# Expert loops with two copies of the raw weight buffers, one per block parity, and a weight load in every block

## The chip, the cores and the metric

The kernel runs on one core of one Trainium2 chip. The metric is device time in microseconds (us) for one launch. Before the change three runs took 3853.66, 3866.01 and 3870.32 us, so the median is 3866.01 us.

## What is computed

Two layers of a transformer-like backbone over 512 latent tokens and 256 context tokens, model width 1024, all in float32. Each layer is a token mixer (layer 0 retention, layer 1 latent attention) followed by a mixture of experts. The mixture is the part that matters here:

```python
eidx = top 8 of 64 experts for each token            # group-limited
flat = eidx.reshape(-1); order = argsort(flat)
gu = ragged_dot(h[tok], w_gu, sizes)                  # w_gu: 64 x 1024 x 512
g, u = split(gu, 2)
y = ragged_dot(silu(g) * u, w_down, sizes)            # w_down: 64 x 256 x 1024
routed[n] = sum over the 8 experts of w[n, k] * y[n, k]
```

Layer 0 routes 768 tokens (6144 rows in all), layer 1 routes 512 tokens (4096 rows). One expert's weights are 2 MB of gate/up and 1 MB of down.

## The kernel before

It runs stage after stage, each in a block of instruction streams written out by hand per engine: conditioning, norm, retention, output projection, then for layer 0 `route`, `experts`, `combine`, then the attention of layer 1 and its own `route`, `experts`, `combine`. The order on every engine is the program's order; semaphores tie the engines together.

`route` sorts the picked tokens by expert and gives each expert as many blocks of 128 rows as it needs, so an expert with more than 128 tokens has two blocks. It leaves in DRAM a table (for each slot of each block the row to fetch and the row to write) and for each block its expert. The number of block pairs is known only at run time (`last_pair`).

`experts` (line 1049) loops over the blocks in pairs; `i` is the pair, `j` the parity, `b = 2i + j`. For one block:

- SyncE (the DMA queue of SP) loads the expert's weights into the raw buffers: `raw_gu` in two halves `s` (the contraction dimension cut in two, 1 MB each), `raw_down` 1 MB. Before a load it waits until VectorE has read the buffer for the block before (`gu_ready[s]`, `down_ready`). `load_if_new` (line 1115) compares the block's expert with the expert of the block before: if it is a new one the DMA is issued, otherwise only the semaphore is raised and the data of the block before are read again. There is one copy of each raw buffer.
- GpSimd (POOL) gathers the block's rows with an indirect DMA (`gather`, line 1154, two row buffers) and scatters the result (`scatter`, line 1164, two buffers `y`). A scatter is issued only after the one before has landed (`y_out`), since the wait stands at the start of `scatter`.
- ScalarE (ACT) copies each raw half to a rounded tile `gu_hi` or `down_hi` (lines 1266, 1270), VectorE (DVE) subtracts it from the raw data to give `gu_lo`, `down_lo` (lines 1324, 1328). Both have two copies by parity. ACT and DVE also evict the turned rows, apply silu and the product, and ACT copies the result `y` (line 1290).
- TensorE (PE) does for each product three passes (hi x hi, hi x lo, lo x hi; lines 78 to 82).

The order in one step of the loop, for block `b`: ACT does xT of `b+2`, prodT of `b`, the down split of `b+1`, the first gate/up half of `b+2`, silu of `b+1` (line 1281), the second half of `b+2`, the copy of `y` of `b`. DVE has the same order. PE turns the rows of `b+2`, turns the product of `b`, multiplies gate/up of `b+1`, then down of `b`.

Of the kernel before, what the change touches and what calls it, by code (L numbers as in the profile page):

```python
# [37 lines left out]
FF = 256  # L38
# [1010 lines left out]
def experts(k, ident, layer, book, h_dram, y_dram):  # L1049
# [7 lines left out]
    K2 = FF // P  # L1057
    HK = KD // 2
    with ExitStack() as ctx:
        raw_gu = k.sb(ctx, "raw_gu", [P, 2, HK, 2 * FF])  # L1060
        raw_down = k.sb(ctx, "raw_down", [P, K2, D])
        gu_hi = k.sb(ctx, "gu_hi", [P, 2, KD, 2 * FF], F32R)
        gu_lo = k.sb(ctx, "gu_lo", [P, 2, KD, 2 * FF], F32R)
        down_hi = k.sb(ctx, "down_hi", [P, 2, K2, D], F32R)
        down_lo = k.sb(ctx, "down_lo", [P, 2, K2, D], F32R)
        expert = k.sb(ctx, "expert", [1, P], I32)
        table = k.sb(ctx, "table", [book.blocks, P, 2], U32)
        table_f = k.sb(ctx, "table_f", [book.blocks, 2, P])
        row_of = k.sb(ctx, "row_of", [P, 2, book.blocks], U32)
        from_row = k.sb(ctx, "from_row", [P, 2], U32)  # L1070
        to_row = k.sb(ctx, "to_row", [P, 2], U32)
# [4 lines left out]
        prod = k.sb(ctx, "prod", [P, FF])  # L1076
        prodT_hi = k.sb(ctx, "prodT_hi", [P, FF], F32R)
        prodT_lo = k.sb(ctx, "prodT_lo", [P, FF], F32R)
        y = k.sb(ctx, "y", [P, 2, D])
        bank = k.ps(ctx, "bank", [P, 8, NC])  # L1080
        turn_ps = bank[:, 0:2].rearrange("p b n -> p (b n)")
        gu_ps = [bank[:, 2], bank[:, 3]]
        small_ps = bank[:, 4, 0:FF]
        y_ps = bank[:, 6:8].rearrange("p b n -> p (b n)")
        gu_in = [k.sem("gu_in0"), k.sem("gu_in1")]
        down_in, expert_in = k.sem("down_in"), k.sem("expert_in")
        gu_hi_ready = [k.sem("gu_hi_ready0"), k.sem("gu_hi_ready1")]
        gu_ready = [k.sem("gu_ready0"), k.sem("gu_ready1")]
        down_hi_ready, down_ready = k.sem("down_hi_ready"), k.sem("down_ready")
        table_in, table_f_ready, table_turned, row_of_ready = (k.sem(x) for x in ("table_in", "table_f_ready", "table_turned", "row_of_ready"))  # L1090
# [3 lines left out]
        passed, cleared = k.sem("passed"), k.sem("cleared")  # L1094
# [5 lines left out]
        gu_w = a["exp_w_gu"][layer].rearrange("e (s k p) n -> e s p k n", s=2, p=P)  # L1100
        down_w = a["exp_w_down"][layer].rearrange("e (k p) n -> e p k n", p=P)
# [3 lines left out]
        def last_pair(eng):  # L1105
            return eng.value_load(book.last_pair[0:1, 0:1], min_val=1, max_val=book.blocks // 2 - 1)

        @block.sync
        def _(sp):
            last = last_pair(sp)  # L1110

            def expert_of(b):
                return sp.value_load(expert[0:1, bass.ds(b, 1)], min_val=0, max_val=E - 1)

            def load_if_new(e, before, dst, src, arrived):

                with sp.If(e > before):
                    sp.dma_start(dst, src.rearrange("o p k n -> p (o k) n")).then_inc(arrived, 16)
                with sp.If(e <= before):
                    sp.sem_inc(arrived, 16)  # L1120

            def load_gate_up(b, e, before):
                for s in range(2):
                    sp.wait_ge(gu_ready[s], b)
                    sp.sem_inc(passed, 1)
                    load_if_new(e, before, raw_gu[:, s], gu_w[bass.ds(e, 1), s], gu_in[s])

            def load_down(b, e, before):
                sp.wait_ge(down_ready, b)
                sp.sem_inc(passed, 1)  # L1130
                load_if_new(e, before, raw_down[:], down_w[bass.ds(e, 1)], down_in)

            sp.dma_start(expert[:], book.expert_dram.rearrange("b o -> o b")).then_inc(expert_in, 16)
            sp.dma_start(table[:], book.table_dram.rearrange("(b p) o -> b p o", p=P)).then_inc(table_in, 16)
            sp.wait_ge(expert_in, 16)
            e0, e1 = expert_of(0), expert_of(1)
            for s in range(2):
                sp.dma_start(raw_gu[:, s], gu_w[bass.ds(e0, 1), s].rearrange("o p k n -> p (o k) n")).then_inc(gu_in[s], 16)
            sp.dma_start(raw_down[:], down_w[bass.ds(e0, 1)].rearrange("o p k n -> p (o k) n")).then_inc(down_in, 16)
            load_gate_up(1, e1, e0)  # L1140
            with sp.Fori(0, last) as i:
                e = [expert_of(2 * i + n) for n in range(4)]
                for j in range(2):
                    b = 2 * i + j
                    load_down(b + 1, e[j + 1], e[j])
                    load_gate_up(b + 2, e[j + 2], e[j + 1])
            load_down(2 * last + 1, expert_of(2 * last + 1), expert_of(2 * last))

        @block.gpsimd
        def _(pool):  # L1150
# [107 lines left out]
        @block.scalar  # L1258
        def _(act):
            last = last_pair(act)  # L1260
            act.sem_inc(y_ready, 1)

            def split_gate_up(i, j, s):
                b = 2 * i + j
                act.wait_ge(gu_in[s], 16 * (b + 1))
                act.activation(gu_hi[:, j, s * HK:(s + 1) * HK], raw_gu[:, s], ACT.Copy).then_inc(gu_hi_ready[s], 1)  # L1266

            def split_down(i, j):
                act.wait_ge(down_in, 16 * (2 * i + j + 1))
                act.activation(down_hi[:, j], raw_down[:], ACT.Copy).then_inc(down_hi_ready, 1)  # L1270
# [24 lines left out]
            copy_xT(0, 1, wait=False)  # L1295
            split_down(0, 0)
            silu(0, 0)
            split_gate_up(0, 1, 0)
            split_gate_up(0, 1, 1)
            with act.Fori(0, last) as i:  # L1300
                for j in range(2):
                    copy_xT(i + 1, j)
                    copy_prodT(i, j)
                    split_down(i + j, 1 - j)
                    split_gate_up(i + 1, j, 0)
                    silu(i + j, 1 - j)
                    split_gate_up(i + 1, j, 1)
                    copy_y(i, j)
            copy_prodT(last, 0)
            split_down(last, 1)  # L1310
            silu(last, 1)
            copy_y(last, 0)
            copy_prodT(last, 1)
            copy_y(last, 1)

        @block.vector
        def _(dve):
            last = last_pair(dve)

            def split_gate_up(i, j, s):  # L1320
                b = 2 * i + j
                at = slice(s * HK, (s + 1) * HK)
                dve.wait_ge(gu_hi_ready[s], b + 1)
                dve.tensor_tensor(gu_lo[:, j, at], raw_gu[:, s], gu_hi[:, j, at].bitcast(F32), ALU.subtract).then_inc(gu_ready[s], 1)  # L1324

            def split_down(i, j):
                dve.wait_ge(down_hi_ready, 2 * i + j + 1)
                dve.tensor_tensor(down_lo[:, j], raw_down[:], down_hi[:, j].bitcast(F32), ALU.subtract).then_inc(down_ready, 1)  # L1328

            def copy_xT(i, j):  # L1330
                dve.wait_ge(xT_hi_ready, 2 * i + j + 1)
# [11 lines left out]
            dve.tensor_copy(table_f[:].rearrange("b o p -> b p o"), table[:]).then_inc(table_f_ready, 1)  # L1343
# [737 lines left out]
```

## Time and profile before

| | before |
|---|---|
| median of three runs | 3866.01 us |
| span of the profiled execution (first to last instruction; the page gives no other time of it) | 3859.7 us |
| TensorE matmul, share of the span | 80% |
| VectorE | 53% |
| ScalarE | 43% |
| GpSimd | 21% |
| mean DMA rate over the span | 177 GB/s |
| expert loop of layer 0, about | 1327 to 2252 us |
| expert loop of layer 1, about | 2962 to 3797 us |
| 1 MB loads of raw_gu, of raw_down, whole program | 256, 128 |

A share is an average over stages that have different limits. The two expert loops are 1760 of the 3860 us. DMA share means the mean busy share of the core's 16 DMA engines; GB/s is what they moved. An entry "idle before, releaser" says how long an engine stood idle ahead of a group of instructions and what ended the idle time.

### The profile page before, as it was taken

To read this page: it belongs to the slowest core of one execution; us is meant where nothing else is said; L and a number is where in the kernel's file an instruction comes from. 1 tells how busy PE (TensorE), PEld (TensorE's weight loads), DVE (VectorE), ACT (ScalarE), POOL (GpSimd) and SP (SyncE) were. 2 spreads that over 40 slices of the span, in tenths; PEclk is the share of its full clock that TensorE was granted. 3 is DMA by queue.
4 is the path that set the end of the run, shared out by engine and by line. 5 is a ranking of instruction groups with operands and counts; after the bars stand their busy time and mean duration, and the time that the engine had idled before them with its cause. 6 is when DMAs were issued, how large, how long until landed. Compare 5 with 4: busy or idle time off the path is not lost. (4 is left out here: it accounts for less than half of the span.)

```text
span 3859.7 us, 45060 instructions
## 1 busy us (share of the span) xinstructions
PE 3097.4 (80%) x15207; PEld 2326.7 (60%) x15207; DVE 2056.7 (53%) x2149; ACT 1659.6 (43%) x1764; POOL 803.8 (21%) x754
## 2 busy tenths in 40 slices
PE   7779999999797589888888824878875988888882
PEld 2279797969486367666676613434363766666661
DVE  6542313141334467767776774332234777766776
ACT  5432222222211167666776611123221666666661
POOL 0000000000000524333443300033104433333330
PEclk9989999999897899999999966978878999999996
DMA  9731111211233287788768862100032878888885
GB/s 317 255 101 54 50 56 39 66 39 34 82 131 108 69 289 247 268 303 300 273 243 284 312 286 73 47 5 0 0 130 83 289 270 301 301 305 295 274 291 229
DMA packets 303819, 684.89 MB, mean 177 GB/s; under 512 B 36246, under 2 KB 73832, under 8 KB 300008
## 3 DMA queue, kind: packets, MB, share of 16 engines
q1 hardware_dynamic: 255516, 591.09, 44.3%
q0 software_dynamic: 44032, 84.06, 5.9%
q10 hardware_dynamic: 4176, 8.39, 0.6%
q8 instruction: 71, 1.16, 0.1%
q14 instruction: 24, 0.20, 0.0%
HBM read 660.99 MB, written 89.52 MB: 194 GB/s over the span
## 5 line engine op out<-in xcount | busy, mean ns | idle before, releaser
L1324 DVE TENSOR_TENSOR gu_lo<-raw_gu,gu_hi 128x2048 fp32r<-128x2048 f32 x288 | 659.4, 2290 | 406.9 <-ACT gu_hi L1266 406.7
L1266 ACT ACTIVATE gu_hi<-raw_gu 128x2048 fp32r<-128x2048 f32 x288 | 551.6, 1916 | 538.8 <-DMA raw_gu<-in_exp_w_gu 538.2
L80 PE MATMUL bank<-gu_hi,xT_hi 128*128 128x512 f32 x1152 | 501.6, 435 | 163.0 <-DVE gu_lo L1324 162.7
L81 PE MATMUL bank<-gu_lo,xT_hi 128*128 128x512 f32 x1152 | 476.2, 413 | 0.0
L82 PE MATMUL bank<-gu_hi,xT_lo 128*128 128x512 f32 x1152 | 476.1, 413 | 0.0
L80 PE MATMUL bank<-w_hi,hT_hi 128*128 128x256 f32 x1536 | 437.4, 285 | 15.5 <-issue 8.3
L82 PE MATMUL bank<-w_hi,hT_lo 128*128 128x256 f32 x1536 | 433.1, 282 | 0.0
L81 PE MATMUL bank<-w_lo,hT_hi 128*128 128x256 f32 x1536 | 430.0, 280 | 0.0
L80 PEld LDWEIGHTS bank<-gu_hi,xT_hi 128*128 128x128 f32 x1152 | 229.4, 199 | 255.2 <-DVE gu_lo L1324 212.2
L1328 DVE TENSOR_TENSOR down_lo<-raw_down,down_hi 128x2048 fp32r<-128x2048 f32 x144 | 330.0, 2292 | 70.2 <-ACT down_hi L1270 61.1
L1161 POOL DMA_INDIRECT rows<-h,from_row x144 | 309.8, 2151 | 122.5 <-POOL from_row L1158 121.6
L1173 POOL DMA_INDIRECT y<-y,to_row x144 | 213.1, 1480 | 584.4 <-ACT y L1290 564.3
L80 PEld LDWEIGHTS bank<-w_hi,hT_hi 128*128 128x128 f32 x1536 | 291.6, 190 | 17.1 <-issue 9.5
L1270 ACT ACTIVATE down_hi<-raw_down 128x2048 fp32r<-128x2048 f32 x144 | 276.6, 1921 | 43.4 <-DMA raw_down<-in_exp_w_down 42.5
L81 PEld LDWEIGHTS bank<-w_lo,hT_hi 128*128 128x128 f32 x1536 | 291.8, 190 | 0.0
L82 PEld LDWEIGHTS bank<-w_hi,hT_lo 128*128 128x128 f32 x1536 | 291.0, 189 | 0.0
L870 POOL MEMSET nowhere<- 128x224 uint32 (+1 forms) x2 | 0.5, 271 | 1348.4 <-POOLq L192 1348.4
L82 PEld LDWEIGHTS bank<-gu_hi,xT_lo 128*128 128x128 f32 x1152 | 231.0, 200 | 55.5
L81 PEld LDWEIGHTS bank<-gu_lo,xT_hi 128*128 128x128 f32 x1152 | 231.4, 201 | 44.0
L80 PE MATMUL bank<-down_hi,prodT_hi 128*128 128x512 f32 x576 | 228.1, 396 | 3.4 <-DVE prodT_lo L1340 3.4
L82 PE MATMUL bank<-down_hi,prodT_lo 128*128 128x512 f32 x576 | 227.4, 395 | 0.0
L81 PE MATMUL bank<-down_lo,prodT_hi 128*128 128x512 f32 x576 | 227.2, 395 | 0.0
(270 smaller groups left out, 5004.5 us busy)
## 6 DMA issues: line engine op xcount, KB each, us to landing
raw_gu<-in_exp_w_gu SPq DMA_DIRECT2D x256, 1024.0 KB, 7.3
raw_down<-in_exp_w_down SPq DMA_DIRECT2D x128, 1024.0 KB, 7.0
ring<-in_ada_w SPq DMA_DIRECT2D x24, 2048.0 KB, 10.7
picked<-y SPq DMA_DIRECT2D x20, 2048.0 KB, 15.2
w<-in_ret_w_in SPq DMA_DIRECT2D x32, 1024.0 KB, 5.8
raw_wo<-in_ret_w_o SPq DMA_DIRECT2D x8, 1024.0 KB, 5.2
raw_oT<-oT SPq DMA_DIRECT2D x4, 1536.0 KB, 8.0
h<-h SPq DMA_DIRECT2D x10, 512.0 KB, 2.6
```

The lines of the kernel that those rows point to most:

```text
L80: pe.matmul(out, hi, w_hi, start=first, stop=False)
L81: pe.matmul(out, hi, w_lo, start=False, stop=False)
L82: return pe.matmul(out, lo, w_hi, start=False, stop=final)
L870: pool.memset(nowhere[:], NOWHERE).then_inc(made, 1)
L1161: pool.indirect_dma_start(rows[:, j], None, h_dram, bass.IndirectOffsetOnAxis(ap=from_row[:, j:j + 1], axis=0), bounds_check=h_dram.shape[ ...
L1173: pool.indirect_dma_start(y_dram, bass.IndirectOffsetOnAxis(ap=to_row[:, j:j + 1], axis=0), y[:, j], None, bounds_check=book.picks - 1, oo ...
L1266: act.activation(gu_hi[:, j, s * HK:(s + 1) * HK], raw_gu[:, s], ACT.Copy).then_inc(gu_hi_ready[s], 1)
L1270: act.activation(down_hi[:, j], raw_down[:], ACT.Copy).then_inc(down_hi_ready, 1)
L1324: dve.tensor_tensor(gu_lo[:, j, at], raw_gu[:, s], gu_hi[:, j, at].bitcast(F32), ALU.subtract).then_inc(gu_ready[s], 1)
L1328: dve.tensor_tensor(down_lo[:, j], raw_down[:], down_hi[:, j].bitcast(F32), ALU.subtract).then_inc(down_ready, 1)
```

## The change

The raw buffers get a leading parity dimension, with one semaphore per copy. The comparison of experts is gone: every block issues its three loads. A load waits for the release of its copy, that is for the block two earlier (`2i + j - 1` releases of a counter that rises once per block). The loads of blocks 0 and 1 are issued without a wait. In each step SP now goes gate/up half 0, half 1, down of one block, where it was down of `b+1`, then gate/up of `b+2`. The tables `table` and `table_f` no longer have memory of their own: they are laid over `y`, whose contents start later.

```diff
-        raw_gu = k.sb(ctx, "raw_gu", [P, 2, HK, 2 * FF])
-        raw_down = k.sb(ctx, "raw_down", [P, K2, D])
+        raw_gu = k.sb(ctx, "raw_gu", [P, 2, 2, HK, 2 * FF])
+        raw_down = k.sb(ctx, "raw_down", [P, 2, K2, D])
...
-        table = k.sb(ctx, "table", [book.blocks, P, 2], U32)
-        table_f = k.sb(ctx, "table_f", [book.blocks, 2, P])
+        y = k.sb(ctx, "y", [P, 2, D])
+        table = y[0:book.blocks, 0, 0:2 * P].bitcast(U32).rearrange("b (p o) -> b p o", o=2)
+        table_f = y[0:book.blocks, 1, 0:2 * P].rearrange("b (o p) -> b o p", o=2)
...
-            def load_if_new(e, before, dst, src, arrived):
-
-                with sp.If(e > before):
-                    sp.dma_start(dst, src.rearrange("o p k n -> p (o k) n")).then_inc(arrived, 16)
-                with sp.If(e <= before):
-                    sp.sem_inc(arrived, 16)
...
+            def load_gate_up(i, j, e, first=False):
                 for s in range(2):
+                    if not first:
+                        sp.wait_ge(gu_ready[s], 2 * i + j - 1)
+                        sp.sem_inc(passed, 1)
+                    sp.dma_start(raw_gu[:, j, s], gu_w[bass.ds(e, 1), s].rearrange("o p k n -> p (o k) n")).then_inc(gu_in[j][s], 16)
+
+            def load_down(i, j, e, first=False):
+                if not first:
+                    sp.wait_ge(down_ready, 2 * i + j - 1)
                     sp.sem_inc(passed, 1)
+                sp.dma_start(raw_down[:, j], down_w[bass.ds(e, 1)].rearrange("o p k n -> p (o k) n")).then_inc(down_in[j], 16)
...
+            for j in range(2):
+                e = expert_of(j)
+                load_gate_up(0, j, e, first=True)
+                load_down(0, j, e, first=True)
+            with sp.Fori(1, last + 1) as i:
                 for j in range(2):
+                    e = expert_of(2 * i + j)
+                    load_gate_up(i, j, e)
+                    load_down(i, j, e)
...
-                b = 2 * i + j
-                act.wait_ge(gu_in[s], 16 * (b + 1))
-                act.activation(gu_hi[:, j, s * HK:(s + 1) * HK], raw_gu[:, s], ACT.Copy).then_inc(gu_hi_ready[s], 1)
+                act.wait_ge(gu_in[j][s], 16 * (i + 1))
+                act.activation(gu_hi[:, j, s * HK:(s + 1) * HK], raw_gu[:, j, s], ACT.Copy).then_inc(gu_hi_ready[s], 1)
```

The down split and the two subtractions of DVE change in the same way (`raw_down[:, j]`, `raw_gu[:, j, s]`).

## Rows read from the trace of the kernel before

**Rows 1.** The page: span, and its costliest groups (busy, mean, idle before, releaser)

```profile
span 3859.7 us, 45060 instructions
...
L1324 DVE TENSOR_TENSOR gu_lo<-raw_gu,gu_hi 128x2048 fp32r<-128x2048 f32 x288 | 659.4, 2290 | 406.9 <-ACT gu_hi L1266 406.7
L1266 ACT ACTIVATE gu_hi<-raw_gu 128x2048 fp32r<-128x2048 f32 x288 | 551.6, 1916 | 538.8 <-DMA raw_gu<-in_exp_w_gu 538.2
L80 PE MATMUL bank<-gu_hi,xT_hi 128*128 128x512 f32 x1152 | 501.6, 435 | 163.0 <-DVE gu_lo L1324 162.7
```

**Rows 2.** Stages: both loops (window, length, busy, clock, DMA share, GB/s)

```profile
1327.00:2252.00 925.00, 775.90 (x3498) 614.94 (x3498) 656.49 (x458) 611.19 (x532) 347.32 (x305) 0.95 0.78 272
2962.00:3797.00 835.00, 696.94 (x3130) 546.72 (x3130) 587.54 (x409) 547.70 (x476) 296.00 (x272) 0.96 0.82 281
```

**Rows 3.** Order of time, layer 1: one turn of the second gate/up half

```profile
3404.02 5.37 SPq L1118 DMA_DIRECT2D raw_gu<-in_exp_w_gu  x2
...
3406.38 2.29 DVE L1324 TENSOR_TENSOR gu_lo<-raw_gu,gu_hi 128x2048 fp32r<-128x2048 f32 x1 [2.37 <-ACT gu_hi L1266]
...
3417.40 1.92 ACT L1266 ACTIVATE gu_hi<-raw_gu 128x2048 fp32r<-128x2048 f32 x1 [3.80 <-DMA raw_gu<-in_exp_w_gu]
...
3419.35 2.29 DVE L1324 TENSOR_TENSOR gu_lo<-raw_gu,gu_hi 128x2048 fp32r<-128x2048 f32 x1 [3.36 <-ACT gu_hi L1266]
...
3421.70 0.79 PE L80 MATMUL bank<-gu_hi,xT_hi 128*128 128x512 f32 x1 [2.41 <-DVE gu_lo L1324]
```

**Rows 4.** Queue of SP: its waits in the loop of layer 0

```profile
SPq L1125 <- DVE gu_lo L1324: 435.5, 147, 8.3
```

**Rows 5.** Lines 1281 and 1118, layer 0 then layer 1: count, durations, first and last start

```profile
L1281 ACT ACTIVATE act_g<-bank x76: 357/366/395, 1350.7 to 2239.1; 128x256 f32<-128x256 f32 x76
...
L1118 SPq DMA_DIRECT2D raw_down<-in_exp_w_down x63: 372/373/387, 1350.2 to 2218.8; - x63
...
DMA to landing us min/median/max: 4.8/7.1/10.3
...
L1281 ACT ACTIVATE act_g<-bank x68: 354/364/392, 2985.1 to 3784.1; 128x256 f32<-128x256 f32 x68
...
L1118 SPq DMA_DIRECT2D raw_down<-in_exp_w_down x63: 372/373/377, 2983.5 to 3764.4; - x63
```

**Rows 6.** Stages: conditioning, start of a loop, middle of a loop, combine

```profile
10.00:90.00 80.00, 63.67 (x261) 21.80 (x262) 58.27 (x22) 43.91 (x13) 0.00 (x0) 1.00 0.95 338
1329.00:1339.00 10.00, 1.55 (x7) 1.55 (x8) 2.50 (x3) 3.82 (x2) 2.48 (x4) 0.50 0.97 352
...
1700.00:1800.00 100.00, 82.38 (x377) 64.58 (x375) 71.30 (x49) 64.92 (x57) 36.77 (x33) 0.97 0.89 314
...
2275.00:2295.00 20.00, 0.00 (x0) 0.00 (x0) 19.23 (x17) 0.00 (x0) 0.00 (x0) 0.50 1.01 431
```

**Rows 7.** Order of time on ACT, layer 0, around a block without loads

```profile
1510.46 0.39 ACT L1281 ACTIVATE act_g<-bank 128x256 f32<-128x256 f32 x1 [0.17 <-PE bank L82]
...
1519.82 0.39 ACT L1281 ACTIVATE act_g<-bank 128x256 f32<-128x256 f32 x1
```

**Rows 8.** Order of time on POOL, and lines 1173 and 1161

```profile
3408.14 1.43 POOL L1173 DMA_INDIRECT y<-y,to_row  x1 [3.98 <-ACT y L1290]
...
3416.12 0.18 POOL L1169 COPY to_row<-row_of 128x1 uint32 x1 [2.62 <-DMA y<-y,to_row]
3421.11 1.44 POOL L1173 DMA_INDIRECT y<-y,to_row  x1 [4.81 <-ACT y L1290]
...
3792.57 0.18 POOL L1169 COPY to_row<-row_of 128x1 uint32 x1 [2.83 <-DMA y<-y,to_row]
...
3794.04 0.97 POOL L1173 DMA_INDIRECT y<-y,to_row  x1 [1.28 <-issue]
...
DMA to landing us min/median/max: 2.1/7.3/9.2
...
L1161 POOL DMA_INDIRECT rows<-h,from_row x144: 1021/2856/3134, 1330.3 to 3751.5; - x144
```

More of the change, by code:

```diff
@@ L1078, in experts @@
         prodT_lo = k.sb(ctx, "prodT_lo", [P, FF], F32R)
-        y = k.sb(ctx, "y", [P, 2, D])
         bank = k.ps(ctx, "bank", [P, 8, NC])
@@ L1084, in experts @@
         y_ps = bank[:, 6:8].rearrange("p b n -> p (b n)")
-        gu_in = [k.sem("gu_in0"), k.sem("gu_in1")]
-        down_in, expert_in = k.sem("down_in"), k.sem("expert_in")
+        gu_in = [[k.sem(f"gu_in{j}{s}") for s in range(2)] for j in range(2)]
+        down_in, expert_in = [k.sem("down_in0"), k.sem("down_in1")], k.sem("expert_in")
         gu_hi_ready = [k.sem("gu_hi_ready0"), k.sem("gu_hi_ready1")]
@@ L1113, in expert_of @@
                 return sp.value_load(expert[0:1, bass.ds(b, 1)], min_val=0, max_val=E - 1)
-            def load_if_new(e, before, dst, src, arrived):
-                with sp.If(e > before):
-                    sp.dma_start(dst, src.rearrange("o p k n -> p (o k) n")).then_inc(arrived, 16)
-                with sp.If(e <= before):
-                    sp.sem_inc(arrived, 16)
-            def load_gate_up(b, e, before):
-                for s in range(2):
-                    sp.wait_ge(gu_ready[s], b)
-                    sp.sem_inc(passed, 1)
-                    load_if_new(e, before, raw_gu[:, s], gu_w[bass.ds(e, 1), s], gu_in[s])
@@ L1128, in load_down @@
[L1128 to L1131, printed above, removed]
+            def load_gate_up(i, j, e, first=False):
+                for s in range(2):
+                    if not first:
+                        sp.wait_ge(gu_ready[s], 2 * i + j - 1)
+                        sp.sem_inc(passed, 1)
+                    sp.dma_start(raw_gu[:, j, s], gu_w[bass.ds(e, 1), s].rearrange("o p k n -> p (o k) n")).then_inc(gu_in[j][s], 16)
@@ L1133, in _ @@
+            def load_down(i, j, e, first=False):
+                if not first:
+                    sp.wait_ge(down_ready, 2 * i + j - 1)
+                    sp.sem_inc(passed, 1)
+                sp.dma_start(raw_down[:, j], down_w[bass.ds(e, 1)].rearrange("o p k n -> p (o k) n")).then_inc(down_in[j], 16)
             sp.dma_start(expert[:], book.expert_dram.rearrange("b o -> o b")).then_inc(expert_in, 16)
-            sp.dma_start(table[:], book.table_dram.rearrange("(b p) o -> b p o", p=P)).then_inc(table_in, 16)
+            sp.dma_start(table, book.table_dram.rearrange("(b p) o -> b p o", p=P)).then_inc(table_in, 16)
@@ L1135, in _ @@
             sp.wait_ge(expert_in, 16)
[L1136 to L1142, printed above, removed]
+            for j in range(2):
+                e = expert_of(j)
+                load_gate_up(0, j, e, first=True)
+                load_down(0, j, e, first=True)
@@ L1143, in _ @@
+            with sp.Fori(1, last + 1) as i:
                 for j in range(2):
-                    b = 2 * i + j
-                    load_down(b + 1, e[j + 1], e[j])
-                    load_gate_up(b + 2, e[j + 2], e[j + 1])
-            load_down(2 * last + 1, expert_of(2 * last + 1), expert_of(2 * last))
+                    e = expert_of(2 * i + j)
+                    load_gate_up(i, j, e)
+                    load_down(i, j, e)
         @block.gpsimd
@@ L1263, in split_gate_up @@
             def split_gate_up(i, j, s):
-                b = 2 * i + j
-                act.wait_ge(gu_in[s], 16 * (b + 1))
-                act.activation(gu_hi[:, j, s * HK:(s + 1) * HK], raw_gu[:, s], ACT.Copy).then_inc(gu_hi_ready[s], 1)
+                act.wait_ge(gu_in[j][s], 16 * (i + 1))
+                act.activation(gu_hi[:, j, s * HK:(s + 1) * HK], raw_gu[:, j, s], ACT.Copy).then_inc(gu_hi_ready[s], 1)
             def split_down(i, j):
-                act.wait_ge(down_in, 16 * (2 * i + j + 1))
-                act.activation(down_hi[:, j], raw_down[:], ACT.Copy).then_inc(down_hi_ready, 1)
+                act.wait_ge(down_in[j], 16 * (i + 1))
+                act.activation(down_hi[:, j], raw_down[:, j], ACT.Copy).then_inc(down_hi_ready, 1)
             def copy_xT(i, j, wait=True):
@@ L1323, in split_gate_up @@
                 dve.wait_ge(gu_hi_ready[s], b + 1)
-                dve.tensor_tensor(gu_lo[:, j, at], raw_gu[:, s], gu_hi[:, j, at].bitcast(F32), ALU.subtract).then_inc(gu_ready[s], 1)
+                dve.tensor_tensor(gu_lo[:, j, at], raw_gu[:, j, s], gu_hi[:, j, at].bitcast(F32), ALU.subtract).then_inc(gu_ready[s], 1)
             def split_down(i, j):
                 dve.wait_ge(down_hi_ready, 2 * i + j + 1)
-                dve.tensor_tensor(down_lo[:, j], raw_down[:], down_hi[:, j].bitcast(F32), ALU.subtract).then_inc(down_ready, 1)
+                dve.tensor_tensor(down_lo[:, j], raw_down[:, j], down_hi[:, j].bitcast(F32), ALU.subtract).then_inc(down_ready, 1)
             def copy_xT(i, j):
@@ L1342, in _ @@
             dve.wait_ge(table_in, 16)
-            dve.tensor_copy(table_f[:].rearrange("b o p -> b p o"), table[:]).then_inc(table_f_ready, 1)
+            dve.tensor_copy(table_f.rearrange("b o p -> b p o"), table).then_inc(table_f_ready, 1)
             dve.wait_ge(table_turned, 1)
```

## The prediction

> **What bounds the kernel now.** I read the page first, for its costliest groups. The two that lead the list belong to the expert loops, and the idle time ahead of them says who is late: ACT stood 538 us ahead of the gate/up copies, nearly all of it until a DMA of raw_gu had landed; DVE stood 407 us behind ACT, and PE 163 us behind DVE [rows 1]. This is one queue of waits, not three: the weight load is late, and everybody behind it passes the wait on. Then I cut out the two loops as stages. They take 925 and 835 us, 1760 together; in them no engine is full (ACT 611 of 925 us, DVE 656 of 925), and the DMA engines are busy 0.78 and 0.82 of the time at 272 and 281 GB/s [rows 2]. So neither the engines nor the transfers are at their limit: the loads come late because they are issued late.
>
> The order of time shows why. DVE reads the second raw half at 3406.38 and is done 2.29 later, at 3408.67. Only then can SP issue the load of the next one (the second of two issues that end at 3404.02 + 5.37 = 3409.39). ACT starts on it at 3417.40, DVE at 3419.35, done at 3421.64, and PE starts at 3421.70 [rows 3]. From release to release this is 3421.64 - 3408.67 = 12.97 us: load about 8.7, ACT and DVE about 4.3, nothing else in between. One buffer goes round, and load and use of it never overlap. SP itself waited 435 us in the loop of layer 0 for DVE to release a half [rows 4]. The mean block takes (2239.1 - 1350.7) / 75 = 11.85 us in layer 0 and (3784.1 - 2985.1) / 67 = 11.93 us in layer 1; 142 intervals, 1687 us [rows 5].
>
> **The change, part by part.** *Second copies.* The release of a half now allows the load for two blocks on, so the ring of load, copy and subtract has two turns in which to close. Its 12.97 us would allow a block every 6.5 us; it leaves the path. What is late next is either the engines or the bytes.
>
> *The engines.* A stretch in which no load was on the way shows what they need: 1510.46 to 1519.82, 9.36 us from silu to silu [rows 7]. ACT's and DVE's busy times per block agree that they are below that (547.7 / 68 = 8.1 and 587.5 / 68 = 8.6 us [rows 2]). If nothing else bound, 142 x (11.88 - 9.36) = 358 us would go.
>
> *The bytes.* There are 76 and 68 blocks [rows 5], and in each loop 63 + 1 loads of raw_down (the one more is the load ahead of the loop). So 12 and 4 blocks reused their expert's weights, and now load them: 16 x 3 x 1024 KB = 50.3 MB more. The loops move now 272 x 925 = 251.6 MB and 281 x 835 = 234.6 MB [rows 2]; after the change 251.6 + 37.7 = 289.3 and 234.6 + 12.6 = 247.2, together 536.5 MB, or 3.8 and 3.6 MB per block. At 9.36 us per block that would ask for 390 to 405 GB/s.
>
> What rate can the 16 engines give here? The expert loads are made of the 2 KB and 4 KB pieces of a weight row. The nearest long stretch with a full queue and 2 KB pieces is conditioning: 338 GB/s at share 0.95 over 80 us. The first 10 us of the expert loop, with three loads queued, gave 352 at 0.97. The best 100 us of the loop as it is gave 314 at 0.89. Combine reads 431, but pieces of 16 KB without gather or scatter beside it [rows 6]. At 338 the bytes need 3.8 MB / 338 = 11.3 and 10.8 us per block, above the 9.36 of the engines: the loops become bound by transfer, and the queue stays filled, since of the six raw halves and downs at most one or two are being read (4.3 us of 22) while the others are on their way. I take 338: it is the longest stretch with a queue that never empties, and 272 / 0.78 = 349 and 281 / 0.82 = 343 per full share [rows 2] give 331 and 326 at 0.95, 338 at 0.97 to 0.98. The ends: 352 from above; from below 322, which is 346 per full share at 0.93.
>
> The tail has no loads in it. The last raw_down is issued at 2218.8 and 3764.4 and lands 7.1 us later [rows 5], 26 us before each loop's end at 2252 and 3797. I keep 26 for each.
>
> Sum for layer 0: 289.3 MB / 338 = 856, and 26: 882 us for 925, saves 43. Layer 1: 247.2 / 338 = 731, and 26: 757 for 835, saves 78. Together 121 us. At 352: 1524 + 52 = 1576, saves 184. At 322: 1666 + 52 = 1718, saves 42. Of the transfer time the reloads alone are 50.3 MB / 338 = 149 us.
>
> *The rest.* SP loses a comparison and two branches per load. It had waited 435 us already, so its own instructions hide behind its waits; if that cover goes, three issues of 0.37 us per block of 11 are still far from a bound [rows 4, 5]. The new order (gate/up, then down, of one block) is the order in which DVE releases them, so no issue stands behind a later release. The loads of blocks 0 and 1 queue up six deep at the start; those of block 0 go first, and the gathers share the engines with three more loads: between 0 and about 9 us lost, as 3 MB take 9 us at 338, against the loads of block 1 that come earlier by about as much. I take zero. Placing the tables over `y` moves no work: the first `y` is written after a whole block, many us after the tables were read. The same instructions run on ACT, DVE and PE.
>
> The sum is made in the profiled execution, span 3859.7 [rows 1], which is 6.3 below the median 3866.0. Carried to the median: 3866 - 121 = 3745.
>
> A rule that bears on the rate: combine's 431 GB/s shows that this core alone reads memory at more than any rate assumed above [rows 6]. The Trainium skill, DMA: Bandwidth & Descriptors, section "Where 436 GB/s comes from", has transfers between device memory and SBUF bound at about 358 GB/s per core; the trace disagrees, with 431. By that rule the two loops could not go below 536.5 / 358 + 52 = 1551 us, an estimate that saves 209.
>
> **The rivals.**
>
> *A: the scatter becomes the ring that closes last.* A scatter waits for the landing of the one before. Now from issue to landing it is 3416.12 - 3408.14 = 7.98 us, and at least 3794.04 - 3792.57 = 1.47 us pass from there to the next issue when its data are ready: 9.45, hidden today because POOL then waits 4.8 us for ACT [rows 8]. With the load queue always full its landing could go from the median 7.3 to the present maximum 9.2, and the ring to 11.35 us per block: 142 x 11.35 = 1612 for 1687, saves 75: 3791. For it: the landing is already long for a quarter of a megabyte, and an indirect issue takes 2.86 us in the loop but 1.02 at its quiet start [rows 8], so that DVE, now busier, costs it more. Against: the queue is at 0.8 already, so much of the worst case is in the median. [...]
>
> *B: the engines deliver less than a filled queue promises, and the reloads cost more than the overlap gives.* This is the case on the other side. Gather, scatter and loads mix on the same 16 DMA engines, and the 0.8 share may be what that mixture allows rather than an empty queue. The point of decision is the rate at which 536.5 MB fit in 1760 - 52 = 1708 us: 314 GB/s, exactly the loop's best 100 us now. At 300: 1788 + 52 = 1840, 80 us more: 3946. For it: 314 is the best that a long stretch of the loop shows. Against: SP's 435 us of waiting show that the queue was short of work, and 352 is reached over 10 us [rows 4, 6].
>
> *C: the rate settles at 311 to 318* and gain and reloads cancel: about 3866.
>
> *D: the transfers do better than 352.* At 352 / 0.97 = 363 GB/s, a full share, the loops take 1478 + 52 = 1530, saves 230: 3636. Conditioning with its full queue at 338 speaks against it.
>
> **How the numbers follow.** The likeliest, rates of 322 to 352 with the loads as the bound: 0.61, at 3745 (3682 to 3824). A: 0.20, at 3791. D: 0.04. C: 0.06. B: 0.09. The range 3690 to 3825 holds the first and A, and leaves out D, C and B. About 0.5% (19 us) can be told from no change: faster 0.61 + 0.20 + 0.04 = 0.85, same 0.06, slower 0.09.
>
> **What would show it.** Right: ACT's idle ahead of the gate/up copies falls from 538 us but does not vanish, and is still put down to DMA; DMA share in both loops 0.94 or more at 325 to 350 GB/s; layer 1 gains more than layer 0; 144 loads of raw_down, 288 of raw_gu; SP still waits for DVE; the landing of a raw load grows from 7 to about 14 us, as four to five are queued. A would show as POOL waiting for the scatter's landing and ACT's copy of y waiting for POOL, at a DMA share under 0.9. B would show as a high share at under 314 GB/s. What would make the prediction wrong is the rate: each 1 GB/s is 536.5 / 338 / 338 = 4.7 us.

## The result and the profile after

Four runs of the changed kernel took 3628.35 to 3639.01 us, median 3630.48, beside a median of 3868.16 for the kernel before in the same series: ratio 0.939, 95% interval 0.9367 to 0.9413. That is 238 us less where 121 were forecast, and below the range. The direction and the mechanism were read rightly, the size was not.

The page of the changed kernel, the lines that answer to [rows 1] (group; busy, mean ns; idle before, releaser), and two that have moved up the list:

```profile
span 3630.1 us, 43794 instructions
...
L1315 DVE TENSOR_TENSOR gu_lo<-raw_gu,gu_hi 128x2048 fp32r<-128x2048 f32 x288 | 659.9, 2292 | 197.6 <-ACT gu_hi L1257 195.4
L1257 ACT ACTIVATE gu_hi<-raw_gu 128x2048 fp32r<-128x2048 f32 x288 | 551.6, 1916 | 338.7 <-DMA raw_gu<-in_exp_w_gu 338.3
L80 PE MATMUL bank<-gu_hi,xT_hi 128*128 128x512 f32 x1152 | 473.4, 411 | 23.6 <-DVE gu_lo L1315 23.0
...
L1165 POOL DMA_INDIRECT y<-y,to_row x144 | 177.8, 1235 | 235.3 <-ACT y L1281 135.9
L1161 POOL COPY to_row<-row_of 128x1 uint32 (+1 forms) x144 | 130.8, 909 | 412.9 <-DMA y<-y,to_row 412.8
...
raw_gu<-in_exp_w_gu SPq DMA_DIRECT2D x288, 1024.0 KB, 15.9
raw_down<-in_exp_w_down SPq DMA_DIRECT2D x144, 1024.0 KB, 15.8
```

The wait of ACT for the loads is down from 538 to 338 us, PE's wait behind DVE from 163 to 24. There are 288 and 144 loads instead of 256 and 128, and a load now lands 15.9 us after its issue instead of 7.3: it stands behind several others. The busy times of these two groups of ACT and DVE are the same to a microsecond.

The stages (window, length, busy of PE, PEld, DVE, ACT and POOL, clock, DMA share, GB/s): both loops, as in [rows 2], then the middle of each, then the same piece of conditioning as in [rows 6]:

```profile
1327.00:2139.00 812.00, 737.40 (x3498) 592.81 (x3498) 659.60 (x458) 611.47 (x532) 397.24 (x304) 0.99 0.98 357
2841.00:3566.00 725.00, 666.59 (x3130) 533.51 (x3130) 590.09 (x410) 547.33 (x476) 334.85 (x273) 0.98 0.96 341
1400.00:2000.00 600.00, 556.02 (x2653) 446.23 (x2652) 497.97 (x345) 462.45 (x404) 313.01 (x230) 1.00 1.00 366
3000.00:3500.00 500.00, 465.01 (x2195) 370.21 (x2194) 412.71 (x287) 382.74 (x333) 246.96 (x190) 1.00 0.99 349
10.00:90.00 80.00, 62.29 (x257) 21.37 (x258) 57.87 (x22) 44.49 (x13) 0.00 (x0) 1.00 0.95 337
```

The loops went from 925 and 835 to 812 and 725 us: 113 and 110 of the 230 us by which the span is shorter. In the middle of the loops the DMA engines are busy all the time now, and they move 366 and 349 GB/s. Line 1272 (silu) gives the pace:

```profile
L1272 ACT ACTIVATE act_g<-bank x76: 353/364/387, 1350.5 to 2126.0; 128x256 f32<-128x256 f32 x76
...
L1272 ACT ACTIVATE act_g<-bank x68: 357/364/387, 2865.0 to 3555.1; 128x256 f32<-128x256 f32 x68
```

(2126.0 - 1350.5) / 75 = 10.34 and (3555.1 - 2865.0) / 67 = 10.30 us per block, where it was 11.85 and 11.93 [rows 5]. The pace isn't even within a loop. In order of time on ACT, near the start of layer 0 and some 20 blocks on:

```profile
1371.79 0.39 ACT L1272 ACTIVATE act_g<-bank 128x256 f32<-128x256 f32 x1 [0.77 <-PE bank L82]
1381.14 0.39 ACT L1272 ACTIVATE act_g<-bank 128x256 f32<-128x256 f32 x1 [0.74 <-PE bank L82]
...
1595.59 0.37 ACT L1272 ACTIVATE act_g<-bank 128x256 f32<-128x256 f32 x1
1606.66 0.36 ACT L1272 ACTIVATE act_g<-bank 128x256 f32<-128x256 f32 x1
```

The intervals from the second block to the eighth are 9.34 or 9.35 us, and silu waits for PE: the pace of the engines, as in [rows 7]. Later blocks are up to 12 us apart (11.07 in the lines shown), and ACT's waits for loads lie there. That the six loads issued at once at the start give a lead that is used up over some eight blocks fits this, but was argued and not tried by itself. The granted clock of TensorE rose too, from 0.95 and 0.96 in the two loops to 0.99 and 0.98. It doesn't set the pace: silu waited for PE in 27 of 144 blocks, 37 us in all.

### The profile page after: what moved, and what is told of

Same layout as the page of the kernel before. It is cut to its first block and busy times, and to the rows that moved or that the text cites. A ratio compares the mean times of both kernels' runs of the same rounds, so it can differ in the third digit from the quotient of the medians.

```text
span 3630.1 us, 43794 instructions
## 1 busy us (share of the span) xinstructions
PE 3020.1 (83%) x15207; PEld 2288.0 (63%) x15207; DVE 2062.6 (57%) x2149; ACT 1659.4 (46%) x1764; POOL 892.3 (25%) x754
## 5 line engine op out<-in xcount | busy, mean ns | idle before, releaser
L80 PE MATMUL bank<-gu_hi,xT_hi 128*128 128x512 f32 x1152 | 473.4, 411 | 23.6 <-DVE gu_lo L1315 23.0
L82 PE MATMUL bank<-gu_hi,xT_lo 128*128 128x512 f32 x1152 | 456.5, 396 | 0.0
L81 PE MATMUL bank<-gu_lo,xT_hi 128*128 128x512 f32 x1152 | 455.6, 396 | 0.0
L1153 POOL DMA_INDIRECT rows<-h,from_row x144 | 285.7, 1984 | 122.5 <-POOL from_row L1150 122.5
L80 PEld LDWEIGHTS bank<-w_hi,hT_hi 128*128 128x128 f32 x1536 | 292.3, 190 | 17.9 <-issue 10.3
L80 PEld LDWEIGHTS bank<-gu_hi,xT_hi 128*128 128x128 f32 x1152 | 218.4, 190 | 87.5 <-DVE gu_lo L1315 45.0
L82 PEld LDWEIGHTS bank<-gu_hi,xT_lo 128*128 128x128 f32 x1152 | 218.0, 189 | 50.5
L81 PEld LDWEIGHTS bank<-gu_lo,xT_hi 128*128 128x128 f32 x1152 | 218.6, 190 | 42.3
L1165 POOL DMA_INDIRECT y<-y,to_row x144 | 177.8, 1235 | 235.3 <-ACT y L1281 135.9
L1161 POOL COPY to_row<-row_of 128x1 uint32 (+1 forms) x144 | 130.8, 909 | 412.9 <-DMA y<-y,to_row 412.8
L565 DVE TENSOR_TENSOR w_lo<-w,w_hi 128x2048 fp32r<-128x2048 f32 x28 | 64.1, 2293 | 288.6 <-ACT w_hi L483 288.6
## 6 DMA issues: line engine op xcount, KB each, us to landing
raw_gu<-in_exp_w_gu SPq DMA_DIRECT2D x288, 1024.0 KB, 15.9
ring<-in_ada_w SPq DMA_DIRECT2D x24, 2048.0 KB, 10.5
```

The source lines that it names most:

```text
L80: pe.matmul(out, hi, w_hi, start=first, stop=False)
L81: pe.matmul(out, hi, w_lo, start=False, stop=False)
L82: return pe.matmul(out, lo, w_hi, start=False, stop=final)
L565: dve.tensor_tensor(w_lo[:, slot], raw[:, slot], w_hi[:, slot].bitcast(F32), ALU.subtract).then_inc(w_ready, 2)
L1153: pool.indirect_dma_start(rows[:, j], None, h_dram, bass.IndirectOffsetOnAxis(ap=from_row[:, j:j + 1], axis=0), bounds_check=h_dram.shape[ ...
L1161: pool.tensor_copy(to_row[:, j:j + 1], row_of[:, 1, bass.ds(b, 1)]).then_inc(to_ready, 1)
```

## The experiments

Theory 1: the two copies open the ring of load, copy and subtract, and then a filled DMA queue sets the pace; only its rate was forecast too low. The rivals: theory 2, the ring of the scatter sets the pace (A of the prediction; a ring is a chain of waits that leads from one use of a buffer to its next); B of the prediction; and, on the rate, that it hangs on the size of the pieces, the place of the weights, or the number of queues. Ratios are to the kernel before on the same chip, since its median moved between 3842 and 3869 us from series to series. The changed kernel itself was run again unchanged (e0_after_again).

> The changed kernel once more, unchanged, beside the next three on the same chip, so that half a per cent between them can be read. Both theories: ratio to the kernel before 0.939 to 0.944.

Measured: 3630.22 us, ratio 0.9391 (0.9378 to 0.9404).

**The costing half alone: single copies, every block loads (e1_single_reload).**

```diff
-                with sp.If(e > before):
-                    sp.dma_start(dst, ...).then_inc(arrived, 16)
-                with sp.If(e <= before):
-                    sp.sem_inc(arrived, 16)
+                sp.dma_start(dst, ...).then_inc(arrived, 16)
```

> The kernel before with single raw buffers, but every block loads: the half of the change that costs. Theory 1: the ring of load, copy and subtract closes in 12 to 13 us for every block; the 16 blocks that reused weights gained some 2 to 3 us each, which is lost: 30 to 50 us slower than before, about 3905, DMA share about 0.83 in the loops. Rival B of the prediction (the mixture of transfers caps the rate at what it was): the reloads cost 50.3 MB / 277 = 180 us, about 4050.

Measured: ratio 1.0042 (1.0022 to 1.0062), 16 us, half of what theory 1 expected. B falls: it asked for 180 us. 50.3 MB more cost little while the ring is the bound, since the DMA engines had room: their share in the middle of layer 0 was 0.79 before (1400 to 2000) and is 0.90 here. The middle of its loop of layer 0:

```profile
1400.00:2100.00 700.00, 585.94 (x2665) 461.41 (x2664) 501.03 (x348) 466.85 (x406) 263.73 (x232) 0.97 0.90 317
```

**The other half alone: two copies, no reload (e2_no_reload).**

```diff
+                with sp.If(e > before):
+                    sp.dma_start(dst, ...).then_inc(arrived, 16)
+                with sp.If(e <= before):
+                    sp.sem_inc(arrived, 16)
```

> The changed kernel with both copies, but blocks whose expert is that of the block before issue no load (the split then reads what the copy held, so the products of these 16 blocks are of other weights). Theory 1 (bytes): 3.31 and 3.45 MB per block at the measured 367 and 353 GB/s are 9.0 and 9.8 us; with the 9.4 us of the engines as the floor, about 9.6 and 10.0 per block, so 65 us less than the changed kernel, about 3565, DMA share in layer 0 about 0.92. Theory 2 (ring of the scatter): the bytes of the loads do not matter, 3615 to 3630.

The kernel leaves out the loads of the 16 blocks, so their products are of other weights. Measured: 3564.31 us, ratio 0.9268 (0.923 to 0.9306). The copies alone are worth 7.3%, the reloads then take back 1.2 points of it: 47 us of 3846, give or take some 17 by the two intervals. So the same 16 reloads cost 16 us before the queue is full and 47 after. Theory 1 had 65 us; theory 2 had at most 15.

**One part alone: a second copy of gate/up only (e6_gu_only).**

```diff
-        raw_down = k.sb(ctx, "raw_down", [P, 2, K2, D])
+        raw_down = k.sb(ctx, "raw_down", [P, K2, D])
...
+                    load_gate_up(i + 1, j, e[j + 2])
+                    load_down(2 * i + j + 1, e[j + 1])
```

> The changed kernel with a second copy of raw_gu alone; raw_down has one copy, its load waits for the block before, and every block loads. Which buffer was the late one? In the kernel before ACT waited 538 us for gate/up and 43 us for down. If only gate/up mattered this gives all of the gain, 3630. If the queue's depth matters, the down load now stands behind two to four queued halves (7 to 11 us) and with the copy and subtraction (4.3 us) closes its own ring in 11 to 15 us: 11.3 us per block, about 3770.

Measured: ratio 0.973 (0.9691 to 0.977), less than half of the gain. Its groups of the copies and the landing of the down load:

```profile
L1258 ACT ACTIVATE gu_hi<-raw_gu 128x2048 fp32r<-128x2048 f32 x288 | 548.1, 1904 | 65.0 <-DMA raw_gu<-in_exp_w_gu 65.0
...
  DMA raw_down<-in_exp_w_down: 411.5, 140
...
DMA to landing us min/median/max: 4.7/6.8/11.3
```

The wait moved from gate/up to down (43 us in the kernel before, 411 here; the 65 us left for gate/up are the starts of the two loops): 6.8 us of landing and 4.2 of copy and subtraction make 11.0, and this kernel runs at 11.2 and 11.1 us per block. The ring of the scatter was close here too: GpSimd waited 701.5 us for landings, and 69 of 144 scatters went out at once after one. But in 72 others the scatter waited for ACT's y, and in the loop of layer 0 PE waited for gathered rows once, while ACT waited for the down load in nearly every block. A buffer that seldom shows in the list of waits can be the next ring.

**Is it the ring of the scatter? Two scatters in flight (e3_two_scatters).**

```diff
-                    pool.wait_ge(y_out, 16 * b)
+                    pool.wait_ge(y_out[j], 16 * i)
```

> The changed kernel with one thing more: a scatter waits for the landing of the scatter two blocks back (one semaphore per parity) instead of the one before, so two can be in flight. In the trace of the changed kernel the scatter went out at once after the landing of the one before in 93 of 142 cases, while the DMA share was 0.98 to 1.0, so both are candidates for what sets 10.3 us per block. Theory 1 (the bytes on a full queue set the pace): no change from the changed kernel, 3620 to 3640 us, DMA share still 0.98. Theory 2 (rival A of the prediction, the ring of the scatter sets the pace): the pace goes to the 9.4 us that the first ten blocks of each loop show, 142 x 0.9 = 130 us less, about 3500; with both limits close together something between, 3570.

Measured: 3627.23 us, ratio 0.9426 (0.9387 to 0.9464), an interval that overlaps that of the changed kernel. GpSimd's idle time only changed its name, from the landing of the scatter (412.8 us) to the result of ACT, and the middles of the loops are those of the changed kernel:

```profile
  ACT y L1282: 601.3, 137
...
1400.00:2100.00 700.00, 651.54 (x3096) 522.75 (x3095) 581.18 (x404) 540.02 (x471) 370.58 (x270) 1.00 1.01 368
3000.00:3500.00 500.00, 468.99 (x2209) 371.94 (x2208) 414.18 (x289) 384.85 (x336) 265.18 (x192) 1.00 0.98 350
```

So theory 2 isn't what bounds the changed kernel. It was close behind: line 1165 of the changed kernel, the scatter, went out in 93 cases as soon as the index copy after the landing of the one before was done (idle before it, times; then the landing):

```profile
  POOL to_row L1161: 89.3, 93
...
DMA to landing us min/median/max: 2.1/7.8/9.5
```

**What sets the rate? Shorter pieces (e7_down_2k)**: `raw_down` in two loads, by halves of its columns.

```diff
+                for h in range(2):
+                    at = slice(h * NC, (h + 1) * NC)
+                    sp.dma_start(raw_down[:, j, :, at], down_w[..., at]...).then_inc(down_in[j], 16)
```

> The changed kernel with the same bytes in smaller pieces: each down load is issued as two, one per half of the columns, so its pieces are 2 KB where they were 4 KB. Theory 1a (the time a DMA engine spends on its pieces sets the pace, and longer pieces are cheaper per byte): in the changed kernel's trace a 2 KB piece takes about 92 ns, a 4 KB piece about 176; 256 pieces of 176 become 512 of 92 over 16 engines, 0.13 us per block more, 18 us in all, ratio to the changed kernel 1.005. Theory 1b (the bytes alone count, whatever the pieces): 1.000.

Measured: 3641.56 us, ratio 0.9414 (0.9397 to 0.9431), 1.0024 of the changed kernel in the same series, half of what theory 1a expected; the two intervals overlap, so a loss of a quarter of a per cent is likely and not certain. Its middles:

```profile
1400.00:2100.00 700.00, 649.59 (x3092) 520.65 (x3091) 580.74 (x403) 539.43 (x469) 346.45 (x269) 1.00 1.01 366
3000.00:3500.00 500.00, 465.63 (x2188) 367.72 (x2187) 411.12 (x285) 381.99 (x332) 238.62 (x189) 1.00 0.99 347
```

All weight pieces are 2 KB here, as in conditioning, and the rate is 366 and 347 at shares of 1.01 and 0.99, 362 and 351 per full share; conditioning has 338 / 0.95 = 356.

**Longer pieces (e4_wide)**: partition `p` holds four adjacent rows of a gate/up half and two of down; TensorE turns the activations by strided reads, so each sum runs over the same products in another order.

```diff
-        gu_w = ...rearrange("e (s k p) n -> e s p k n", s=2, p=P)
-        down_w = ...rearrange("e (k p) n -> e p k n", p=P)
+        gu_w = ...rearrange("e (s p k) n -> e s p k n", s=2, p=P)
+        down_w = ...rearrange("e (p k) n -> e p k n", p=P)
...
+                    half = rows[:, j, kk // HK * HK * P:(kk // HK + 1) * HK * P].rearrange("p (m k) -> p k m", k=HK)
+                    mm = pe.transpose(turn_ps[:, kk * P:(kk + 1) * P], half[:, kk % HK], ident[:])
```

> The changed kernel with the same bytes in longer pieces: partition p holds four adjacent rows of a gate/up half and two adjacent rows of down, so that every piece of a load is 8 KB (the rows of the activations are turned with the same permutation, by strided reads of TensorE). Theory 1a: combine's 16 KB pieces ran at 417 GB/s per full share, 2 KB at 352 to 365; 8 KB should give 390 to 410, or 9.3 to 9.8 us per block, at the floor of the engines of 9.4: 142 x 0.6 to 0.8, 85 to 115 us less than the changed kernel, ratio to before about 0.915, and the DMA share falls under 0.97. Theory 1b (bytes at some fixed rate near 360): no change.

Measured: 3711.42 us, ratio 0.9595 (0.958 to 0.9611): slower than the changed kernel by 81 us, where 100 less were expected. A miss, and the most telling run. The loads were early: ACT's wait for them fell from 338 to 62 us, and the DMA share fell to 0.92. In the order of time on GpSimd and PE, layer 0:

```profile
1502.21 1.03 POOL L1165 DMA_INDIRECT y<-y,to_row  x1 [0.96 <-PE bank L1198]
...
1510.65 1.11 POOL L1161 COPY to_row<-row_of 128x1 uint32 x1 [5.32 <-DMA y<-y,to_row]
1512.73 1.03 POOL L1165 DMA_INDIRECT y<-y,to_row  x1 [0.96 <-POOL to_row L1161]
...
1523.93 1.03 POOL L1165 DMA_INDIRECT y<-y,to_row  x1 [0.96 <-POOL to_row L1161]
```

```profile
1513.29 1.98 PE L1198 MATMUL bank<-ident,rows 128*128 128x128 f32 x8 [3.37 <-DMA rows<-h,from_row]
...
DMA to landing us min/median/max: 2.1/8.5/11.4
```

The scatters go out 10.5 and 11.2 us apart, each as soon as the one before is down, as 121 of the 144 do; their landing rose from 7.8 us (median of the changed kernel) to 8.5, at most 11.4. The gather of the next rows stands behind that wait on GpSimd's queue, comes late, and PE waits for rows. The blocks take 11.05 and 10.66 us. This is rival A, near the 11.35 us that it was priced at, in a kernel where the loads are no longer the bound.

**Both (e5_wide_two_scatters)**: e4_wide with the edit of e3_two_scatters.

> The longer pieces (8 KB) together with two scatters in flight. With the longer pieces alone ACT never waited for a load, and the blocks ran at 9.4 us with a stall of 4 to 8 us every few blocks, in which PE waited for gathered rows and GpSimd for the landing of a scatter (623 us in all). Theory 3: with 8 KB pieces ahead of each of their own pieces gather and scatter land later, and the ring of the scatter, which holds the gather behind it on GpSimd's queue, sets the pace (rival A of the prediction). Taking that ring away then gives the pace of the engines: 142 x 9.4 = 1335 and some 75 us of ends, 127 less than the changed kernel: about 3505, ratio to before 0.906. If instead the landing of the gathers alone is what stalls PE, this is no faster than the longer pieces alone, 3700.

Measured: 3563.66 us, ratio 0.9272 (0.9256 to 0.9287), the fastest that leaves no work out, 1.3% below the changed kernel; the 8 KB pieces that cost 81 us alone are a gain once the ring is open. PE's wait for gathered rows fell from 174 to 49 us, although a gather now lands 10.3 us after its issue (median; 8.0 in e4_wide): it was the wait ahead of the gather that held PE. It isn't the 0.906 expected: its blocks take (2097.1 - 1355.7) / 75 = 9.9 us and 9.8 in layer 1. In layer 0 the queue is full again, at a higher rate; in layer 1 it is nearly so:

```profile
1400.00:2000.00 600.00, 583.90 (x2786) 485.00 (x2785) 524.01 (x364) 485.81 (x424) 335.23 (x243) 1.00 1.00 385
3000.00:3500.00 500.00, 489.76 (x2307) 400.13 (x2305) 432.50 (x301) 401.39 (x351) 267.55 (x194) 1.00 0.94 354
```

**Between the two: gate/up in 4 KB pieces, with one scatter in flight (e10_gu_4k) and with two (e11_gu_4k_two_scatters).** The same rearrangement with pairs of rows.

> The changed kernel with gate/up in 4 KB pieces, as down has already (a partition holds pairs of adjacent rows). Theory 1a: a DMA engine needs 32 + 16 pieces of about 173 ns and 9 of 164 ns per block, 9.8 us where it needed 10.3: 142 x 0.4 = 55 us less, ratio 0.925, if the ring of the scatter stays out of the way. Theory 3: pieces twice as long ahead of each piece of the scatter make its ring longer too, and the gain is smaller or gone: 0.935 to 0.95.

> Gate/up in 4 KB pieces and two scatters in flight. Theory 3: the ring of the scatter is gone and the shorter engine time shows in full: ratio 0.925 or below. If the pieces do not matter: 0.939.

Measured: 0.9432 (0.9405 to 0.9459) and 0.9338 (0.9322 to 0.9355). With one scatter in flight the gain is gone, with two it shows, but smaller than expected. The ranks are as theory 3 says: with one scatter in flight, longer pieces give 0.939, 0.943 and 0.960, with two 0.943, 0.934 and 0.927 (gate/up in 2, 4 and 8 KB). The gain with two was overrated.

**Is what is left bytes? (e14_wide_two_scatters_no_reload)**: e5_wide_two_scatters with the edit of e2_no_reload.

> 8 KB pieces, two scatters in flight, and no load for a block whose expert is that of the block before (the 16 blocks' products are of other weights). If what is left above the 9.4 us of the engines in the kernel with 8 KB pieces and two scatters (10.0 us per block, ratio 0.927) is bytes, this comes to 9.4 to 9.6: 142 x 0.45 = 65 us less, ratio 0.910. If something else holds it, 0.925.

Measured: 3526.66 us, ratio 0.9175 (0.9156 to 0.9193): 37 us less, of 65 expected. The blocks of e5_wide_two_scatters took some 66 us more than 9.4 each, so a little over half of that were bytes. What is left, 9.5 us per block in layer 0, is TensorE's own pace; it is busy 597 of 600 us there:

```profile
1400.00:2000.00 600.00, 597.46 (x2905) 502.71 (x2904) 544.94 (x381) 510.22 (x443) 260.63 (x253) 1.00 0.90 345
```

In layer 1, at 9.7, it was not traced further.

**Place of the weights (e9_swap_weights)**: each layer's experts load the other's weights.

```diff
-        gu_w = a["exp_w_gu"][layer]...
+        gu_w = a["exp_w_gu"][1 - layer]...
```

> The changed kernel in which each layer's experts load the other layer's expert weights (the products are of other weights; sizes, counts and order are the same). In the changed kernel the loop of layer 0 moved 368 GB/s in its middle and that of layer 1 350 at about the same share. If the place of the weights in memory sets it, the two rates change places. If it is the mix (layer 0 has more gathered and scattered rows per block, in 4 KB pieces), they stay: 368 and 350.

Measured: a single execution, 3606.12 us; 367 GB/s from 1400 to 2000 and 355 from 3000 to 3500. The rates did not change places. The counts were not quite the same as expected: with other products in layer 0, layer 1 routed its tokens to 66 blocks instead of 68, so the time can't be compared, only the rates.

**Number of queues (e12_down_on_act_queue)**: ScalarE issues the down loads after its copy of y.

```diff
+            def load_down(b, j):
+                act.wait_ge(down_ready, b - 1)
+                ...
+                act.dma_start(raw_down[:, j], down_w[bass.ds(e, 1)]...).then_inc(down_in[j], 16)
```

> The changed kernel in which ScalarE's queue issues the down loads (a block and a half ahead, after the copy of y), and SP's queue only gate/up. The same bytes and pieces, over two queues of the 16 DMA engines. Theory 4 (a DMA engine does better with pieces from several queues side by side, which is why layer 0, with more gathered and scattered rows per block, ran at 366 GB/s and layer 1 at 349): the rate of layer 1 rises to 360 or more and the time falls by 30 us, ratio 0.931. Theory 1a (only the number and size of pieces count): the rates stay 366 and 349, ratio 0.939, or worse by what ScalarE's issues cost, 0.4 to 2 us per block if they hold it up.

Measured: ratio 0.9502 (0.9486 to 0.9518); 363 and 348 GB/s. Theory 4 falls; with the issues on ACT the kernel is 1.2% slower than the changed one. PE's wait behind DVE's subtraction rose from 23 to 102 us; why was not traced. The same edit went on top of the longer pieces and two scatters (e13_wide_two_scatters_act_queue).

> 8 KB pieces, two scatters in flight, and the down loads on ScalarE's queue: candidate for the fastest. Theory 4: below the 0.927 of the same without ScalarE's queue. Theory 1a: 0.927 or above.

Measured: 0.9347 (0.9326 to 0.9367), above 0.9272.

**The longer pieces alone on the kernel before (e8_before_wide).**

> The kernel before (single copies, reuse of weights kept) with the longer pieces alone. The ring of load, copy and subtract sets its pace. A 1 MB load needs 1.05 / 350 = 3.0 us of engine time with the short pieces and 2.6 with the long ones; of a load of 8.7 us with two or three others in the queue that takes about 1 us per block: 100 to 140 us less, ratio about 0.967. If the landing is latency and not transfer: under 40 us less.

Measured: ratio 0.9797 (0.9781 to 0.9812), 79 us less; (2198.2 - 1349.3) / 75 = 11.3 us per block instead of 11.85. The direction was right, the size too large (100 to 140). The median landing of a gate/up half only fell from 7.3 to 7.1 us, so the way in which the half microsecond per block is gained stays open. The piece size that cost 81 us beside two copies and a single scatter gives 79 beside single copies: there the scatter has time, and waited for ACT's y in 140 of 144 cases.

## Why the prediction was wrong, point by point

*The ring of the one raw buffer bounds the kernel: right.* Opening it for gate/up alone gave 2.7%, for both 6.1% (7.3% without the reloads), and the wait moved as the ring says.

*The reloads are bytes and nothing else: right for the filled queue, not for the tail (below).* They cost 16 us while the ring bounds, 47 once the queue does. B, 80 us slower, and C, no change, fell with the result; 314 GB/s was what the ring let through (317 in e1_single_reload, at a share of 0.90), and no limit of the mixture, which goes at 366.

*The loops become bound by transfer, the engines' floor of 9.36 stays below: right.* The share is 0.98 and 0.96, the early blocks run at 9.35. The row for the floor was misread, though: between 1510.46 and 1519.82 loads were on the way, and ACT waited 0.56 us for a half of gate/up and 0.73 for the down weights.

```profile
1509.99 0.37 SPq L1118 DMA_DIRECT2D raw_down<-in_exp_w_down  x1
...
1516.16 1.92 ACT L1270 ACTIVATE down_hi<-raw_down 128x2048 fp32r<-128x2048 f32 x1 [0.73 <-DMA raw_down<-in_exp_w_down]
```

That 9.36 is still the engines' pace was luck, or slack that hid these waits; the changed kernel shows it. The engine that sets it is TensorE, which the prediction did not name when it compared the engines, though it was the fullest, busy 776 of 925 us [rows 2].

*The rate of a filled queue, 338 GB/s: this term failed.* The last load of each loop lands at 2121.5 and 3548.4 in the changed kernel, 17.5 us before the ends at 2139 and 3566. So the transfers took 812 - 17.5 = 794.5 and 725 - 17.5 = 707.5 us, and 289.3 and 247.2 MB went at 364 and 349 GB/s. The sum had 856 and 731 us for them: 61.5 and 23.5 too many, together 85 of the 109 us by which the span was missed. The step was to take conditioning's 338 at a share of 0.95 as a queue that never empties [rows 6]. It empties: the unchanged stage shows 337 at 0.95 again beside loops at 1.00. Carried to a full share it is 356, and the loops together moved 536.5 / (794.5 + 707.5) = 357. The records of single pieces say the same: a 2 KB piece took 92 ns of a DMA engine in conditioning, 92 in the middle of the changed kernel's loop of layer 0 and 95 in that of layer 1. The same division was made for the loops, and then multiplied by 0.95 to 0.98 again, without a row that said a full queue stops there.

*The tail of 26 us in each loop: a second term that was too large,* 17 us over both. In the kernel before, the last block of each loop reused its expert's weights, so one whole block stood behind the last load: ACT copies the down weights twice, with no load in between (the last was issued at 2218.8 [rows 5]):

```profile
2226.31 1.93 ACT L1270 ACTIVATE down_hi<-raw_down 128x2048 fp32r<-128x2048 f32 x1
...
2233.91 1.91 ACT L1270 ACTIVATE down_hi<-raw_down 128x2048 fp32r<-128x2048 f32 x1
```

In the changed kernel that block loads too, and only 17.5 us remain. The prediction counted the 16 reloads as bytes but kept the tail that one of them had made. With 356 GB/s and this tail the sum is 536.5 / 356 + 35 = 1542 us of loops, 5 more than measured.

*Left open:* why layer 0 moves 366 GB/s and layer 1 349. With the other layer's weights (367 and 355) and with a second queue (363 and 348) layer 0 stays ahead. Layer 0 has more gathered and scattered rows, but no run changed these alone, and in layer 1 the 2 KB pieces themselves took longer (95 ns for 92).

*D, 3636 us at a full share (363 GB/s), was given 0.04 and came out.* What was held against it was the row that failed. That it fits to 6 us is in part luck: its rate was 6 GB/s too high and its tails 17 us too long, and the two nearly cancel.

*A, the ring of the scatter:* not the bound of this change (e3_two_scatters), but real, and near the price given, as soon as the pieces ahead of its own are longer (e4_wide).

*Layer 1 gains more than layer 0: wrong,* 110 and 113 us, as layer 0's rate was the higher one. *A raw load lands about 14 us after its issue:* 15.9. *144 and 288 loads, SP still waiting for DVE:* as told.

*The rule of the Trainium skill on the 358 GB/s* (DMA: Bandwidth & Descriptors, "Where 436 GB/s comes from"): the trace disagrees here too, with 366 over 600 us and 385 in e5_wide_two_scatters. Its estimate, 209 us saved, came nearer than the forecast, since a full queue of 2 and 4 KB pieces happens to run there (357 over both loops).

The same page's section "SWDGE vs HWDGE vs iDMA" in the Trainium skill has each DMA engine go round its queues and switch at packet boundaries. If so, longer pieces on one queue delay those of the other; that is argued from the page. The landings of the scatter agree, each pair without and with 8 KB pieces: 7.8 and 8.5 us (e4_wide), 7.9 and 8.8 with two in flight (e5_wide_two_scatters), 7.3 and 8.2 with single copies (e8_before_wide).

## What to carry to other kernels

When a change fills a DMA queue, price the bytes at the rate per full share of the nearest rows, not at a rate measured where the share is below one; here the loops reached 1.00, and each 1% of rate was 15 us. When a ring is opened, look for the next one of nearly the same length, also among those that hardly show in the waits: the down buffer at 11.2 us and the scatter, which came out at 10.7 to 11.05 with the longer pieces, were both hidden behind 11.9. Bytes that cost little while a ring bounds (16 us) are paid for once it is open (47), so removing a reuse and adding a copy should be judged together. And a stretch that is kept as it is, like the tail here, should be looked at for work that the change touches.

## What was not expected of the hardware

Longer pieces can make a kernel slower: the same bytes in 8 KB instead of 2 and 4 KB pieces cost 81 us, because the scatter, on another queue, landed later and held back the gather behind it. And a filled queue shows on SP itself. Its issues had taken 0.37 to 0.39 us [rows 5]; in the changed kernel, with up to five loads ahead, those of down take 1.8 in the median and up to 6.1. The pieces decide (their length or their number), not the bytes: the queue is as full in e10_gu_4k and, for layer 0, in e5_wide_two_scatters, and there they take 0.37 and 0.33. No run says where the limit lies. The down loads of the changed kernel, then the gate/up loads of e5_wide_two_scatters:

```profile
L1126 SPq DMA_DIRECT2D raw_down<-in_exp_w_down x144: 372/1782/6072, 1327.9 to 3536.8; - x144
```

```profile
L1120 SPq DMA_DIRECT2D raw_gu<-in_exp_w_gu x288: 332/333/374, 1331.5 to 3472.8; - x144
```
